# One weight transfer per expert with 24 KB rows, and separate output sums for even and odd experts with pads skipped, in an encoder with mixture-of-experts layers

**Profile.** How to read it: one execution, slowest core, us unless ns; L and a number is a source line. 1 busy time by engine, 2 the same in 40 slices (tenths; PEclk the granted TensorE clock), 3 DMA queues, 4 the chain that set the end, 5 groups by cost and what they waited for, 6 DMA issues and landing times.

```text
span 1887.1 us, 49501 instructions
## 1 busy us (share of the span) xinstructions
PE 1753.0 (93%) x19916; PEld 1188.1 (63%) x19917; DVE 630.7 (33%) x1320; ACT 245.8 (13%) x457; POOL 667.9 (35%) x800
## 2 busy tenths in 40 slices
PE   6999998999999999999939999899999999999991
PEld 4576556667767667677614455666777767677770
DVE  4634353322332223222142244433223222233214
ACT  0045120101111011011102112000011101110110
POOL 0200004445554555544320000444455544545532
PEclk9999999999999999999969999999999999999996
DMA  7440045999999999999941224389999999999983
GB/s 286 112 161 1 22 179 198 328 353 371 386 382 383 351 378 369 369 378 381 346 143 67 89 101 186 142 320 345 365 388 374 384 366 379 365 389 388 373 273 106
DMA packets 102808, 532.14 MB, mean 282 GB/s; under 512 B 19484, under 2 KB 21276, under 8 KB 52816
## 3 DMA queue, kind: packets, MB, share of 16 engines
q1 hardware_dynamic: 65808, 435.58, 57.7%
q0 software_dynamic: 31568, 81.34, 17.1%
q10 hardware_dynamic: 5360, 14.20, 2.1%
HBM read 492.15 MB, written 49.61 MB: 287 GB/s over the span
## 4 chain that ended last, share of the span: by engine, by line
DMA 41%; PE 41%; issue 9%; POOLq 4%; DVE 2%; POOL 1%; ACTq 0%; ACT 0%; DVEq 0%; SPq 0%
PE ps L542 39%; DMA sum<-work 38%; POOLq L1525 3%; DMA xperm<-tokens,work 3%; PE ps L802 1%; PE ps L557 1%; POOL xperm L1550 1%; DVE xres L1120 1%; POOLq L1531 1%; DMA lnp<-in_ln_in_b 0%; DVE work L1109 0%; DVE xres L1123 0%; POOL sum L1571 0%; POOL work L1545 0%; DMA xperm<-sum 0%
## 5 line engine op out<-in xcount | busy, mean ns | idle before, releaser
L542 PEld LDWEIGHTS ps<-work,ring 128*64 128x64 f32 x16384 | 697.2, 141 | 98.4 <-issue 83.4
L542 PE MATMUL ps<-work,ring 128*64 128x96 f32 x16384 | 721.0, 250 | 11.2 <-DVE work L1305 10.0
L542 PE MATMUL ps<-ring,work 128*96 128x512 f32 (+1 forms) x1152 | 526.3, 601 | 6.4 <-DVE work L1313 4.8
L1550 POOL DMA_INDIRECT xperm<-tokens,work x384 | 397.0, 1034 | 198.6 <-POOL work L1545 109.3
L1571 POOL DMA_INDIRECT sum<-work x128 | 188.7, 1474 | 483.5 <-issue 464.5
L542 PEld LDWEIGHTS ps<-ring,work 128*96 128x96 f32 (+1 forms) x1152 | 182.0, 166 | 262.3 <-issue 248.4
L1322 DVE TENSOR_TENSOR work<-work,ps 128x192 f32<-128x192 f32 x128 | 45.3, 354 | 606.0 <-PE ps L542 463.7
L1305 DVE STREAM_TRANSPOSE work<-xperm 128x768 f32<-128x768 f32 x128 | 125.0, 977 | 204.9 <-DMA xperm<-tokens,work 204.9
L965 ACT ACTIVATE work<-ps,work 96x512 f32<-96x512 f32 x128 | 87.5, 684 | 807.8 <-PE ps L542 770.2
L542 PE MATMUL ps<-ring,xT 128*128 128x512 f32 (+1 forms) x384 | 156.2, 565 | 0.3 <-DVE xT L1463 0.3
L1518 POOL DMA_DIRECT2D tokens<-xperm x8 | 4.4, 555 | 395.3 <-ACT xperm L926 395.3
(11 more groups left out here) (135 smaller groups left out, 705.9 us busy)
## 6 DMA issues: line engine op xcount, KB each, us to landing
ring<-in_exp_w_gate SPq DMA_DIRECT2D x128, 1024.0 KB
ring<-in_exp_w_up SPq DMA_DIRECT2D x128, 1024.0 KB
ring<-in_exp_w_down SPq DMA_DIRECT2D x128, 1024.0 KB
xperm<-tokens,work POOLq DMA_INDIRECT x384
ring<-in_o_w_in SPq DMA_DIRECT2D x8, 768.0 KB
sum<-work POOLq DMA_DIRECT2D x8, 512.0 KB, 9.7
tokens<-xperm POOLq DMA_DIRECT2D x8, 512.0 KB, 2.9
xperm<-sum ACTq DMA_DIRECT2D x8, 512.0 KB, 5.4
```

Source lines behind the costliest of these rows:

```text
L542: return nc.tensor.matmul(o, lhsT, rhs, start=first, stop=last)
L1550: pool.indirect_dma_start(out=xg[0:rows, u, k, :], out_offset=None, in_=xs[l].rearrange("t (a c) -> (t a) c", a=4), in_offset=bass.Indirec ...
```

**Old kernel.**

| | us |
|---|---|
| median of 3 runs | 1889.8 (1880.75 to 1891.06) |
| profiled execution, its own time | 1889.03 |
| its span in the trace | 1887.1 |
| PE busy | 1753.0 (93%) |
| PE weight load busy | 1188.1 (63%) |
| VectorE / ScalarE / GpSimd busy | 630.7 / 245.8 / 667.9 |
| weight queue of SyncE | 435.58 MB, 65808 packets, 57.7% of 16 DMA engines' span |
| queue of GpSimd | 81.34 MB, 31568 packets, 17.1% |
| queue of ScalarE | 14.20 MB, 5360 packets, 2.1% |

**Reference program.**

```python
def moe_ffn(x, router_w, router_b, w_gate, w_up, w_down, sh_gate, sh_up, sh_down):
    ...
    # 64 experts, 8 chosen for each of the 512 tokens; wts are the weights of the choice
    def expert_block(args):
        toks, rw, e = args
        xb = x_pad[toks]
        hb = jax.nn.silu(xb @ w_gate[e]) * (xb @ w_up[e])        # 1024 -> 256
        return (hb @ w_down[e]) * rw[:, None].astype(xb.dtype)   # 256 -> 1024
    yb = lax.map(expert_block, (...))
    routed = jax.ops.segment_sum(yb.reshape(P, D), row_tok, num_segments=T + 1)[:T]
    shared = (jax.nn.silu(xt @ sh_gate) * (xt @ sh_up)) @ sh_down
    return (routed + shared).reshape(B, S, D)

# in each layer, behind the mixer:
x = layer_norm(DEEPNORM_ALPHA * x + ffn, ln_ffn_g[i], ln_ffn_b[i])
```

**Patch.** Five things change together. The host lays the gate, up and down weights of an expert side by side, so that a partition's 24 KB are contiguous in DRAM, and one transfer fills a slot, counted by 16 instead of 48. `sum` becomes two tensors for each layer, one for even and one for odd experts, and a scatter no longer waits for the scatter of the other parity. The scatter always names 96 rows, and its bound is now the last token, with out-of-range rows skipped rather than written. At the end of a layer both sums are read back and added in turn. Both sums are zeroed at the start (20 stores instead of 10).

```diff
--- before.py
+++ after.py
@@ -51,6 +51,7 @@
 SLOTS = 4
 SLOT = 3 * D * FE // P
 PER_ITEM = 48
+EXPERT_STEP = 16
 
 SHARED = {2: (0, 1), 3: (2,), 4: (3,), 5: (4,), 6: (5,), 7: (6, 7)}
 
@@ -64,9 +65,13 @@
     return item % SLOTS
 
 
+def is_expert(item):
+    return any(first <= item < first + E for first in IT_EXP)
+
+
 def full_value(item):
 
-    return PER_ITEM * (item // SLOTS + 1)
+    return sum(EXPERT_STEP if is_expert(k) else PER_ITEM for k in range(slot_of(item), item + 1, SLOTS))
 
 
 def build(nc, t, out):
@@ -181,6 +186,7 @@
 
         xg = xperm[:].rearrange("p t d -> p (t d)")[:, 0:4 * 8 * NB].rearrange("p (b k c) -> p b k c", b=4, c=256)
         of_xg, of_rows = xperm[:, 0, :], xperm[:, 1, :]
+        odd_sum = work[:, 72:72 + NT * D].rearrange("p (t d) -> p t d", t=NT)
         xT_w = xT[:].rearrange("p j t -> p (j t)")
         sh_down = xT_w[:, 0:2048].rearrange("p (c d) -> p c d", c=FC)
         xgT = xgT_w.rearrange("p (b j s) -> p b j s", b=2, j=NK)
@@ -200,7 +206,7 @@
 
 
         xs = [nc.dram_tensor(f"tokens{l}", [T, D], F32).ap() for l in range(DEPTH)]
-        acc = [nc.dram_tensor(f"sum{l}", [T + NB, D], F32).ap() for l in range(DEPTH)]
+        acc = [[nc.dram_tensor(f"sum{l}_{b}", [T + NB, D], F32).ap() for b in range(2)] for l in range(DEPTH)]
 
 
         def rings(item, lo, hi):
@@ -319,11 +325,9 @@
                     sp.wait_ge(s["of_sc"], q)
                     sp.sem_inc(sp_tick, 1)
                 sp.nop()
-                for dst, name in ((of_gate, "exp_w_gate"), (of_up, "exp_w_up")):
-                    sp.dma_start(dst, t[name][l, bass.ds(e, 1), :, :].rearrange("a (p j) f -> p (a j) f", j=NK))\
-                        .then_inc(s["of_w"], 16)
-                sp.dma_start(of_down, t["exp_w_down"][l, bass.ds(e, 1), :, :].rearrange("a (p c) d -> p (a c) d", c=FC))\
-                    .then_inc(s["of_w"], 16)
+                w = t["exp_w"][l, bass.ds(e, 1), :, :].rearrange("a p (i c) -> p (a i) c", c=2 * D)
+                for i, dst in enumerate((of_gate, of_up, of_down)):
+                    sp.dma_start(dst.rearrange("p j f -> p (j f)").unsqueeze(1), w[:, i:i + 1, :]).then_inc(s["of_w"], 16)
                 sp.wait_ge(s["of_w"], q * 48 + 48)
                 sp.sem_inc(sp_tick, 1)
 
@@ -433,7 +437,7 @@
                 pool.sem_inc(s["of_gat"], 1)
                 pool.wait_ge(s["of_y"], q + 1)
                 pool.sem_inc(pool_tick, 1)
-                pool.indirect_dma_start(out=acc[l], out_offset=bass.IndirectOffsetOnAxis(ap=of_idx[0:NB, :], axis=0),
+                pool.indirect_dma_start(out=acc[l][0], out_offset=bass.IndirectOffsetOnAxis(ap=of_idx[0:NB, :], axis=0),
                                         in_=ysb[0:NB, 0, :], in_offset=None, bounds_check=T + NB - 1, oob_is_err=True,
                                         compute_op=ALU.add).then_inc(s["of_sc_dma"], 16)
                 pool.wait_ge(s["of_sc_dma"], dma_count)
@@ -490,11 +494,7 @@
             load_shared(IT_SH0, 0)
 
             def load_expert(l, e, slot):
-                g, u, d = expert(slot)
-                for dst, name in ((g, "exp_w_gate"), (u, "exp_w_up")):
-                    sp.dma_start(dst, t[name][l, bass.ds(e, 1), :, :].rearrange("a (p j) f -> p (a j) f", j=NK))\
-                        .then_inc(slot_full[slot], 16)
-                sp.dma_start(d, t["exp_w_down"][l, bass.ds(e, 1), :, :].rearrange("a (p c) d -> p (a c) d", c=FC))\
+                sp.dma_start(ring[:, slot:slot + 1, :], t["exp_w"][l, bass.ds(e, 1), :, :].rearrange("a p c -> p a c"))\
                     .then_inc(slot_full[slot], 16)
 
             def load_experts(l, frees):
@@ -522,7 +522,7 @@
                 load_owin(n)
             overflow_sp(sp, 0)
             sp.sem_inc(counts_read, 1)
-            sp.wait_ge(acc_in[NT - 1], 16)
+            sp.wait_ge(acc_in[NT - 1], 32)
             load_owin(3)
             sp.wait_ge(v_mm, NT)
             load_wout(IT_OWOUT, "o_w_out", 0)
@@ -680,7 +680,7 @@
 
                     slot = slot_of(IT_EXP[l] + u)
 
-                    pe.wait_ge(slot_full[slot], (n - u) * (PER_ITEM // SLOTS) + full_value(IT_EXP[l] + u))
+                    pe.wait_ge(slot_full[slot], (n - u) * (EXPERT_STEP // SLOTS) + full_value(IT_EXP[l] + u))
                     pe.wait_ge(xgT_done, n + (base + 1))
                     if not first:
                         pe.wait_ge(h_done, n + base)
@@ -988,7 +988,8 @@
 
                 act.wait_ge(acc_ready, l + 1)
                 for tt in range(NT):
-                    act.dma_start(xperm[:, tt, :], acc[l][tt * P:(tt + 1) * P, :]).then_inc(acc_in[tt], 16)
+                    for b, dst in ((0, xperm), (1, odd_sum)):
+                        act.dma_start(dst[:, tt, :], acc[l][b][tt * P:(tt + 1) * P, :]).then_inc(acc_in[tt], 16)
 
             norm_and_turn(0)
             act.wait_ge(ln_done, NT)
@@ -1025,7 +1026,7 @@
                 act.dma_start(router, t["router_w"][l].rearrange("(p j) e -> p j e", j=NK)).then_inc(router_in, 16)
                 act.dma_start(rb_w, t["router_b"][l].partition_broadcast(P)).then_inc(router_in, 16)
 
-            act.wait_ge(acc_out, 16 * DEPTH * (NT + 1))
+            act.wait_ge(acc_out, 32 * DEPTH * (NT + 1))
             load_router(0)
 
 
@@ -1153,11 +1154,12 @@
 
                 def tile(tt):
                     if tt == 0:
-                        dve.wait_ge(acc_in[0], 16 * (l + 1))
-                        nc.vector.tensor_tensor(xres[:, 0, :], xres[:, 0, :], xperm[:, 0, :], ALU.add).then_inc(first_sum, 1)
-                        dve.wait_ge(first_sum, l + 1)
+                        dve.wait_ge(acc_in[0], 32 * (l + 1))
+                        for b, src in ((0, xperm), (1, odd_sum)):
+                            nc.vector.tensor_tensor(xres[:, 0, :], xres[:, 0, :], src[:, 0, :], ALU.add).then_inc(first_sum, 1)
+                            dve.wait_ge(first_sum, 2 * l + b + 1)
                     else:
-                        dve.wait_ge(acc_sum, l * (NT - 1) + tt)
+                        dve.wait_ge(acc_sum, 2 * (l * (NT - 1) + tt))
                 return tile
 
             def bc(ap, shape):
@@ -1565,13 +1567,11 @@
                     pool.wait_ge(row_cp, n + (base + 1))
                     pool.wait_ge(y_dve, n + (base + 1))
                     pool.wait_ge(y_act, n + (base + 1))
-                    if not (first and u == 0):
-                        pool.wait_ge(scattered[1 - b], (n - u) * 8 + (16 * ((u + 1) // 2) + 16 * (l * E // 2)))
                     pool.sem_inc(pool_tick, 1)
-                    by_rows(n, ROW_STEPS, ROW_STEPS[1:], lambda rows: pool.indirect_dma_start(
-                        out=acc[l], out_offset=bass.IndirectOffsetOnAxis(ap=idx_cur[0:rows, u:u + 1], axis=0),
-                        in_=ysb[0:rows, b, :], in_offset=None, bounds_check=T + NB - 1, oob_is_err=True,
-                        compute_op=ALU.add).then_inc(scattered[b], 16))
+                    pool.indirect_dma_start(
+                        out=acc[l][b], out_offset=bass.IndirectOffsetOnAxis(ap=idx_cur[0:NB, u:u + 1], axis=0),
+                        in_=ysb[0:NB, b, :], in_offset=None, bounds_check=T - 1, oob_is_err=False,
+                        compute_op=ALU.add).then_inc(scattered[b], 16)
 
                 for u in range(SLOTS):
                     gather(u, u, True, 0)
@@ -1590,8 +1590,10 @@
                 pool.sem_inc(acc_ready, 1)
                 pool.wait_ge(sh_y, 2 * NT * (l + 1))
                 for tt in range(1, NT):
-                    pool.wait_ge(acc_in[tt], 16 * (l + 1))
-                    pool.tensor_tensor(xres[:, tt, :], xres[:, tt, :], xperm[:, tt, :], ALU.add).then_inc(acc_sum, 1)
+                    pool.wait_ge(acc_in[tt], 32 * (l + 1))
+                    for b, src in ((0, xperm), (1, odd_sum)):
+                        pool.tensor_tensor(xres[:, tt, :], xres[:, tt, :], src[:, tt, :], ALU.add).then_inc(acc_sum, 1)
+                        pool.wait_ge(acc_sum, 2 * (l * (NT - 1) + tt - 1) + b + 1)
 
 
             pool.memset(zeros, 0.0).then_inc(zero_set, 1)
@@ -1600,11 +1602,12 @@
             for l in range(DEPTH):
                 for lo in range(0, T + NB, P):
                     hi = min(lo + P, T + NB)
-                    pool.dma_start(acc[l][lo:hi, :].rearrange("p (a c) -> p a c", a=8),
-                                   zeros[0:hi - lo, :].unsqueeze(1).to_broadcast([hi - lo, 8, P])).then_inc(acc_out, 16)
+                    for b in range(2):
+                        pool.dma_start(acc[l][b][lo:hi, :].rearrange("p (a c) -> p a c", a=8),
+                                       zeros[0:hi - lo, :].unsqueeze(1).to_broadcast([hi - lo, 8, P])).then_inc(acc_out, 16)
             pool.dma_start(bconsts[:], t["bconsts"]).then_inc(bconst_in, 16)
             pool.dma_start(tok_all[:], t["tok_all"]).then_inc(bconst_in, 16)
-            pool.wait_ge(acc_out, 16 * DEPTH * (NT + 1))
+            pool.wait_ge(acc_out, 32 * DEPTH * (NT + 1))
```

(4 more changed lines are left out.)

**Predicted.** It took TensorE as almost at its floor in the expert loops, with full DMA engines and scatter waits keeping the same pace. Terms -15 - 16 + 15 = -16 us gave 1874 us, between 1848 and 1896.

**After the run.** Slower: a run takes 6.2% more time than it did.

The changed kernel takes 2002.38 us (median of 4 runs, 1998.85 to 2009.98), against 1885.89 us before in the same comparison. The ratio is 1.0623, with a 95% interval of 1.0575 to 1.0671: it is 6% slower. The profiled execution has a span of 1996.8 us, 109.7 us more than before.

The account below looks back on a forecast made before the run.

Parts of the forecast that it names:

- longer rows: Expert weight loads: fewer, longer weight rows move the same 3 MB, so they were given no gain or cost.
- the price of always issuing 96 rows: Scatters of the expert loops: the prediction has no term for always issuing 96 rows with skipped pads.
- The rival: Expert loops: small gathers and scatters wait behind 24 KB rows, TensorE stalls 32 us, giving 1906 us; slower had chance 0.14.
- TensorE near its floor: Expert loops: TensorE busy 339.80 of 350 us, so freeing scatters returns only its idle time, perhaps 15 us a layer.
- The two sums: Scatters and layer ends: separate sums free scatters from waiting, 15 us less in loops and 16 us less in tails.
- the loops: Expert loops of both layers: scatters that no longer wait return half the idle time of TensorE, 15 us less.
- the tails: Layer ends: the last scatters overlap or start sooner, about 10 us less in layer 0 and 6 us in layer 1.
- the second sum: Behind the experts: more GpSimd additions and read-backs cost 6 us in layer 0, 8 in layer 1, 1 for read-backs.

**Why the prediction was wrong.**

The forecast was 1874 us, a little faster than the 1886 us of before; the changed kernel takes 2002 us, 6% slower.

**The main cause of the loss is the row length of the weight transfer.** The prediction gave longer rows nothing, since they move the same 3 MB. With nothing else changed, the kernel before takes 1896 us with one transfer of 8 KB rows, 1912 us with two transfers of 12 KB rows and 2010 us with one of 24 KB rows (the last two are one run each). The changed kernel goes from 2002 to 1929 us when its one transfer is given 8 KB rows (four runs each). This is the step that failed. That leaves 1929 us where 1874 were forecast, and the main cause of this part is a second step that failed, the price of always issuing 96 rows in a scatter, told below.

**How it costs the time.** The weights themselves are not read more slowly. From 450 to 800 us a weight packet holds an engine for 286 ns before (78.3% of 16 engines over 350 us, 15341 packets, 7.3 KB each) and for 870 ns after (71.3%, 4591 packets, 21.8 KB), which is 25 bytes per ns in both. But the token gathers run in the same 16 engines, and their small rows come through more slowly: at the same place of a group of four experts the tokens of one expert landed 4.9 us after their last issue before, and 12.2 us after it in the changed kernel (the medians of the waits in this window are 5.2 and 12.2 us). With the row length alone changed in the kernel before, from 8 to 24 KB, the waits for gathers grow from 60.4 us (26 waits) to 110.0 us (19 waits). Weights are asked for two experts ahead (a slot is loaded again after the down product of its old expert, with 2 x 9.0 us of products between that and the next use), and landed in 12.8 us, so they could bear a delay. The gather had 6.8 us from its last issue to the time when VectorE was free to turn (transpose) its tokens (504.7 to 511.4). Once in four experts TensorE needs VectorE's pick, a comparison from which it builds the table of token slots for four more experts, and VectorE makes the pick behind the late turn. There TensorE stops, in one such place for 3.38 us, and its next gate and up products run at a granted clock of 0.53 and take 7.58 us instead of 5.51. From 450 to 800 us the 8 stops take 30.0 us and the slow products behind them 12.6 us more than at full clock, 1.33 us for each of 32 experts; before it was 14.0 us for 36 experts, 0.39 us each. The difference of 0.94 us is most of the 1.2 us by which an expert got longer. The Trainium skill says in "DMA: Bandwidth & Descriptors", section "Queues, rings and completion order", that an SDMA engine goes round its queues and drains a whole packet of one before it turns to the next. The trace fits this, with weight packets of 3.0 times the bytes and gathers that land 7.3 us later, but the order in which the engines served the queues is not seen in it, so this link is argued and not shown. That the lateness is what costs was tested by itself: with the 24 KB rows kept and each gather issued one expert earlier, the changed kernel takes 1936 us instead of 2002, 66 of the 73 us that the 8 KB rows give back.

**The rival named the mechanism, with too small a size.** The prediction's way to a slower time was this one: small gathers wait behind long rows, and TensorE stalls about 0.25 us for each expert, 32 us in all. With the row length alone changed it is 73 us in the changed kernel and 114 us in the kernel before, 0.57 and 0.89 us for each of 128 experts. Two things were not in that price: the stops fall in one step of four, 2.07 to 4.64 us each, and each of them is followed by products at a lower clock.

**TensorE near its floor was read rightly, and was a warning.** From 450 to 800 us TensorE was busy 339.80 of 350 us before, and the DMA engines were at a share of 1.00. The prediction drew from it that little could be gained. It also meant that little slack was left to hide a loss in the DMA engines, and this was priced too low.

**The two sums give the forecast gain, but not in this form.** The forecast was 31 us less, 15 in the loops and 16 in the tails (from the last product of a layer to the read-back of the sums), and 15 us more for the second sum. With the old weight transfers and 96, 80 or 64 rows a scatter by the count of the expert, the two sums take 1861 us, and by the spans this is 41.5 us less up to the read-backs of the two layers (26.3 and 15.2) and 14.1 us more behind them (6.0 and 8.1). The cost of the second sum was right, and a quarter of the gain was missed. The tails gave less than forecast: 9.6 us in layer 0, where it was 15.2, a gain of 5.6 and not 10, and 8.2 us in layer 1, where it was 13.5, a gain of 5.4 against the 6 forecast. So some 30 us came from before the last products, twice the 15 forecast for the loops.

**The 96 rows were overlooked.** The prediction gave the skipped pads (rows beyond the last token) no price, and no reason for it. They have one: with the old weight transfers and two sums, always 96 rows against 96, 80 or 64 by count cost 1931 against 1861 us, 70 us for some 2900 more rows, though the queues move the same bytes. With 96 rows the DMA engines deliver 360 GB/s in the loop and with rows by count 386, and TensorE waits for weights. Two scatters in flight at once are not the whole cause: in the changed kernel with 8 KB rows the time stays when the scatters run in series again (1927 against 1929 us). But how much the 96 rows cost depends on what else limits the loop. In series, with one weight transfer of 8 KB rows, they and the second sum together are worth 31 us (1927 against 1896 us), less than half of the 70 us that the rows alone cost when the scatters run free.

**The parts do not add up.** The weight transfer alone is 124 us slower than before, the scatters alone 45 us, both together 117 us. With 24 KB rows the loop waits for gathers and leaves the DMA engines at a share of 0.90, so that more work in the scatters can go unfelt; with 8 KB rows the engines are full (0.98) and it is felt. This reading of the sum is argued from the shares and was not tried by itself. Of the 124 us, 114 are the row length and some 10 the single transfer from the common tensor, which costs nothing in the changed kernel (1929 against 1931 us with three transfers). How the changed kernel would run with 24 KB rows and rows by count was not tried, so what the 96 rows cost inside it stays open.

**What to carry to other kernels.**

When small, urgent transfers share full DMA engines with large ones that have slack, the row length of the large ones sets how late the small ones land: keep their rows short (2002 to 1929 us here), or ask for the small ones earlier (2002 to 1936 us by one expert more of lead). Count the rows that an indirect transfer issues and not only the bytes that it moves, for the skipped rows took time here. And where two parts of a change act on one resource, time each alone: here one of them held a gain of 26 us that the rest hid.

**What the runs showed of the hardware.**

- A weight packet of 21.8 KB in the mean (rows of 24 KB) held a DMA engine for 870 ns, one of 7.3 KB (rows of 8 KB) for 286 ns, at the same 25 bytes per ns. Longer rows gained nothing: the kernel before took 1896, 1912 and 2010 us with rows of 8, 12 and 24 KB.
- Row length moves the delay from one queue to the other: in the changed kernel a weight load landed in 12.7 us (median, 450 to 800 us) with 24 KB rows and in 21.2 us with 8 KB rows, while the turns waited 49.0 us for gathers with the first and not at all with the second.
- Rows of an indirect scatter that are skipped by the bound are missing from the bytes of the queues (536.54 MB with and without them), but they are among its packets (2928 more under 512 B). They cost about 24 ns each of the kernel's time where the scatters ran free (70 us / 2900), and the profile's written bytes contain them (66.58 against 54.59 MB). Whether something is really written for them isn't settled by these runs.
- A stop of TensorE of 3.38 us was followed by a stretch of 5 us at a granted clock of 0.53. Behind each of the 8 stops of 2.07 to 4.64 us in 450 to 800 us, the gate and up products took 6.62 to 7.58 us instead of 5.51.
